# Three more places for wide weight slabs, and another order of the last two gate groups

## What was changed

Three more places hold wide slabs. SLOT_DEAD lies over k_t, dist and s_raw, and stays in the ring to the end; SLOT_WT (over wt) and SLOT_LOW (over the last part of the room of in_hi and in_lo) hold one slab each and then leave the ring. Six wide slabs instead of three are issued between the values' slabs. The gate's groups 2 and 3 are finished behind the last piece, group 3 in two halves; the square root's table is loaded ahead of the last squares; the product with g_final is taken before the norm is known, and the last scaling is shared by VectorE and ScalarE.

```diff
@@ -79,19 +79,25 @@
-SLOTS_FIRST, SLOTS = 3, 8
-SLOT_KEYS, SLOT_SUMS, SLOT_PAGES = 3, 4, 5
+SLOTS_FIRST, SLOTS = 3, 11
+SLOT_KEYS, SLOT_SUMS, SLOT_PAGES, SLOT_DEAD, SLOT_WT, SLOT_LOW = 3, 4, 5, 8, 9, 10
 PAGE_SLOTS_UNTIL = 40
 def wide_slots():
-    order = [SLOT_PAGES + 2, SLOT_PAGES, SLOT_PAGES + 1]
+    order = [SLOT_DEAD, SLOT_PAGES + 2, SLOT_PAGES, SLOT_PAGES + 1, SLOT_WT, SLOT_LOW]
     order += [(s - GV0) % SLOT_PAGES for s in range(OUT0 - SLOT_PAGES, OUT0)]
     held = list(order)
+    def ended(slot):
+        return slot in (SLOT_WT, SLOT_LOW) or (len(held) >= PAGE_SLOTS_UNTIL and slot in (SLOT_PAGES, SLOT_PAGES + 1))
     while len(held) < SLABS - OUT0:
         slot = held[-len(order)]
-        if len(held) >= PAGE_SLOTS_UNTIL and slot in (SLOT_PAGES, SLOT_PAGES + 1):
+        while ended(slot):
             order.remove(slot)
             slot = held[-len(order)]
         held.append(slot)
@@ -149,6 +155,9 @@
 WIDE = ([(OUT, j) for j in range(OUTS)] + [(UP, j) for j in range(UP_OUTS)] + [(DOWN, j) for j in range(OUTS)]
         + [(GATE, j) for j in range(OUTS)])
+LATE = len(WIDE) - 2
 PIECE_K = 2
 PIECES_PER_SLAB = SLAB_K // PIECE_K
 W_RING = 3
@@ -158,7 +167,7 @@
 PIECE = PIECE_K * BANK
 LAG = 11
+HALF_BANK = BANK // 2
 def wide_slab_list():
@@ -300,10 +309,12 @@
         page = r_pages.tensor("page", [P, RING, H * QK])
         wt = r_pages.tensor("wt", [P, SEQ // P, H, OWN])
         slot += [slot_pages.tensor(f"weight_slot_pages{i}", [P, KT * P]) for i in range(3)]
+        slot_wt = slot_pages.tensor("weight_slot_wt", [P, KT * P])
         wp = r_late.tensor("wp", [P, PKT, D])
         r_late.sub(4 * KT * P)
         relu = r_late.tensor("relu", [TO, 2, BANK])
         relu_sq = r_late.tensor("relu_sq", [TO, 2, BANK])
+        y_last = relu[:, 0, :]
         mix = top.tensor("mix", [P, KT, TO])
         h_map = top.sub(4 * KT * TO * 4)
         h_early, h_late = h_map.again(), h_map.again()
@@ -323,7 +334,13 @@
         for i in range(2):
             in_hi.append(h_late.tensor(f"in_hi{i}", [P, KT, TO], F32R))
             in_lo.append(h_late.tensor(f"in_lo{i}", [P, KT, TO], F32R))
+        slot_low = SbufMap(nc, h_late.at - 8 * KT * TO, h_late.at).tensor("weight_slot_low", [P, KT * P])
+        dead_map = top.again()
+        slot += [dead_map.tensor("weight_slot_dead", [P, KT * P]), slot_wt, slot_low]
         k_t = top.tensor("k_t", [P, 2, T])
+        dist = top.tensor("dist", [P, SEQ])
+        s_raw = top.tensor("s_raw", [P, NPG, 2 * H])
+        assert top.at >= dead_map.at
         w_hi = top.tensor("w_hi", [P, W_RING, PIECE], F32R)
         w_lo = top.tensor("w_lo", [P, W_RING, PIECE], F32R)
         ws_t = top.tensor("ws_t", [P, G, OWN])
@@ -352,7 +369,6 @@
         lam = top.tensor("lam", [P, 4])
         lam_dot = top.tensor("lam_dot", [P, 4])
         lam_sel = top.tensor("lam_sel", [P, P])
-        dist = top.tensor("dist", [P, SEQ])
         q_t = top.tensor("q_t", [P, H, TO])
         k_own = top.tensor("k_own", [P, H, TO])
         v_own = top.tensor("v_own", [P, H, TO])
@@ -365,7 +381,6 @@
         row0 = top.tensor("row0", [P, NPG], I32)
         rows = top.tensor("rows", [P, NPG], I32)
         key_bias = top.tensor("key_bias", [P, NPG, H])
-        s_raw = top.tensor("s_raw", [P, NPG, 2 * H])
         probs = top.tensor("probs", [P, NPG, 2 * H])
         mx_part = top.tensor("mx_part", [P, 2 * H])
         mx_col, mx_diag = mx_map.tensor("mx_col", [2 * H, 1]), mx_map.tensor("mx_diag", [2 * H, 2 * H])
@@ -388,7 +403,8 @@
         gv_s = top.tensor("gv_s", [P, G])
         p_own = top.tensor("p_own", [P, PKT, TO])
         scale_g = top.tensor("scale_g", [P, 1])
-        row_ss = top.tensor("row_ss", [TO, 3, OUTS])
+        row_ss = top.tensor("row_ss", [TO, 3, OUTS + 1])
         row_rs = top.tensor("row_rs", [TO, 3])
         acc = ctx.enter_context(nc.psum_tensor("acc", [P, ACC_BANKS, BANK], F32))
@@ -451,7 +467,7 @@
         turned_done, turned_scaled = sem("turned_done"), sem("turned_scaled")
         row_sum, row_root, row_ready = sem("row_sum"), sem("row_root"), sem("row_ready")
         sig_done, sig_used = sem("sig_done"), sem("sig_used")
-        y_ready = sem("y_ready")
+        y_gained, y_ready, y_ready_act = sem("y_gained"), sem("y_ready"), sem("y_ready_act")
         out_k, out_v, out_gv, out_y = sem("out_k"), sem("out_v"), sem("out_gv"), sem("out_y")
         block = ctx.enter_context(nc.Block())
@@ -503,6 +519,17 @@
                 elif slot_of(s) in (SLOT_KEYS, SLOT_SUMS):
                     sp.wait_ge(group_done, E_GV)
+                elif slot_of(s) == SLOT_DEAD:
+                    sp.wait_ge(own_kept, H)
+                    sp.wait_ge(s_left, H)
+                    sp.wait_ge(max_part, 1)
+                elif slot_of(s) == SLOT_WT:
+                    sp.wait_ge(group_done, E_V)
+                elif slot_of(s) == SLOT_LOW:
+                    sp.wait_ge(o_turned, 1)
                 elif slot_of(s) >= SLOT_PAGES:
                     sp.wait_ge(wlo_done, K_PIECES + PAGE_PLACE_ENDS[slot_of(s) - SLOT_PAGES] + 1)
@@ -520,20 +547,26 @@
                 slab(s)
                 if s % 3 == 2 and s // 3 < X_PARTS:
                     rest(s // 3)
-            for s in range(K0, V0 + 4):
+            for s in range(K0, V0 + 1):
                 slab(s)
             slab(OUT0)
+            for s in range(V0 + 1, V0 + 4):
+                slab(s)
             slab(OUT0 + 1)
+            slab(OUT0 + 2)
             slab(V0 + 4)
-            slab(OUT0 + 2)
+            slab(OUT0 + 3)
+            slab(OUT0 + 4)
             slab(V0 + 5)
+            slab(OUT0 + 5)
             slab(V0 + 6)
             slab(V0 + 7)
             sp.dma_start(p_own[:, :, :], t_in["p_own"]).then_inc(p_own_in, 16)
-            for s in range(OUT0 + 3, SLABS):
+            for s in range(OUT0 + 6, SLABS):
                 slab(s)
-                if s == OUT0 + 7:
+                if s == OUT0 + 10:
                     sp.wait_ge(group_done, GROUPS)
                     sp.dma_start(res[:, :], t_in["x_tok"]).then_inc(res_in, 16)
@@ -552,9 +585,10 @@
                     sp.wait_ge(attn_ready, NORMS)
                     sp.dma_start(g_final[:, :], t_in["g_final"].to_broadcast([TO, D])).then_inc(g_final_in, 16)
             for j in range(OUTS):
-                sp.wait_ge(y_ready, j + 1)
-                sp.dma_start(t_out["y"][:, j * BANK:(j + 1) * BANK], res[:, j * BANK:(j + 1) * BANK]
-                             ).then_inc(out_y, 16)
+                sp.wait_ge(y_ready_act if j % 2 else y_ready, j // 2 + 1)
+                sp.dma_start(t_out["y"][:, j * BANK:(j + 1) * BANK],
+                             y_last if j == OUTS - 1 else res[:, j * BANK:(j + 1) * BANK]).then_inc(out_y, 16)
             sp.wait_ge(out_y, 16 * OUTS)
             sp.wait_ge(out_k, 16)
             sp.wait_ge(out_v, 16)
@@ -1243,7 +1277,7 @@
                 if m == PARTS_AT:
                     mix_hi(2)
                 ended = ENDS_AT.get(m - 3)
-                if ended is not None and WIDE[ended][0] in (UP, GATE):
+                if ended is not None and WIDE[ended][0] in (UP, GATE) and ended < LATE:
                     what, j = WIDE[ended]
                     act.wait_ge(w_used, LAST_PIECE[ended] + 1)
                     if what == UP:
@@ -1260,7 +1294,7 @@
                         act.activation(sig[:, j % 2, :], acc[0:TO, wide_bank(ended), :], ACT.Sigmoid,
                                        scale=row_rs[:, 1:2]).then_inc(sig_done, 1)
                 ended = ENDS_AT.get(m - 5)
-                if ended is not None and WIDE[ended][0] != UP:
+                if ended is not None and WIDE[ended][0] != UP and ended < LATE:
                     squares(ended)
                 ended = ENDS_AT.get(m - 8)
                 if ended is not None and WIDE[ended][0] == UP:
@@ -1269,8 +1303,37 @@
                 if ended is not None and WIDE[ended][0] in (OUT, DOWN):
                     next_hi(ended)
                 ended = ENDS_AT.get(m - 9)
-                if ended is not None and WIDE[ended] in ((OUT, OUTS - 1), (DOWN, OUTS - 1), (GATE, OUTS - 1)):
+                if ended is not None and WIDE[ended] in ((OUT, OUTS - 1), (DOWN, OUTS - 1)):
                     row_norm((OUT, DOWN, GATE).index(WIDE[ended][0]))
+            j = OUTS - 2
+            act.wait_ge(sig_used, j - 1)
+            act.wait_ge(w_used, LAST_PIECE[LATE] + 1)
+            act.activation(sig[:, j % 2, :], acc[0:TO, wide_bank(LATE), :], ACT.Sigmoid, scale=row_rs[:, 1:2]
+                           ).then_inc(sig_done, 1)
+            squares(LATE)
+            act.wait_ge(sig_used, OUTS - 2)
+            act.wait_ge(w_used, PIECES)
+            for i in range(2):
+                cols = slice(i * HALF_BANK, (i + 1) * HALF_BANK)
+                act.activation(sig[:, (OUTS - 1) % 2, cols], acc[0:TO, wide_bank(len(WIDE) - 1), cols], ACT.Sigmoid,
+                               scale=row_rs[:, 1:2]).then_inc(sig_done, 1)
```

(68 more changed lines are left out.)

## What the kernel has to compute

```python
def trunk_layer(h, p_i, ...):
    z = rmsnorm(h, g_mix) @ w_in                      # 2048 -> 5120: q, k, v, u, v_g
    z_q, z_k, z_v, z_u, z_g = jnp.split(z, [...], axis=-1)
    o = rmsnorm(attend(q, k, v, lam), g_sub) * (1.0 - lam_init)
    sg = chunk_gate(gelu(z_u), rmsnorm(gelu(z_g), g_v), w_s, b_s)
    h = h + jnp.concatenate([attn_out, sg], axis=-1) @ w_out              # "out": 2048 x 2048
    h = h + jnp.square(jax.nn.relu(rmsnorm(h, g_ffn) @ w_up)) @ w_down    # "up", "down": 2048 x 8192, 8192 x 2048
    gate = jax.nn.sigmoid(rmsnorm(h, g_ple) @ w_ple_gate)                 # "gate": 2048 x 2048
    h = h + (p_i @ w_ple_proj) * gate
    return h, k, v, gv
...
y = rmsnorm(h, g_final)
```

## Where the time went without the edit

| | |
|---|---|
| median of 3 runs | 859.66 us (857.94 to 869.84) |
| the profiled execution's own time | 860.66 us |
| its span, slowest core | 858.9 us (all cores 846.8 to 858.9) |
| TensorE busy | 802.2 us (93%) |
| VectorE busy | 634.8 us (74%) |
| ScalarE busy | 465.7 us (54%) |
| transfers | 257.68 MB, mean 300 GB/s |

### Its profile

One profiled execution on the slowest core, in us unless ns is written; L12 is line 12 of the kernel. 1 busy time (PEld: TensorE's weight loads), 2 busy tenths in 40 slices (PEclk: granted clock), 3 DMA queues, 4 the chain that ended last, 5 costly groups with the idle time before them and its releaser, 6 DMA issues.

```text
span 858.9 us, 10727 instructions; the slowest of 8 cores (846.8 to 858.9 us)
## 1 busy us (share of the span) xinstructions
PE 802.2 (93%) x4241; PEld 533.3 (62%) x4241; DVE 634.8 (74%) x712; ACT 465.7 (54%) x548; POOL 132.7 (15%) x114
## 2 busy tenths in 40 slices
PE   4798999999999999899999979999999999999884
PEld 4798999999744469555555545555545455545442
DVE  3542688999666634789888858887878788777785
ACT  2321312112344422578787757777767667666774
POOL 2323432334345400000111010111000000000000
PEclk9989999999999999999999989999999999999998
DMA  8887995669996756999999999999999999999980
GB/s 235 276 263 260 323 286 194 221 199 319 337 343 246 272 216 239 324 329 340 343 346 325 339 333 340 345 337 335 344 347 340 328 345 346 338 330 346 344 302 26
DMA packets 42934, 257.68 MB, mean 300 GB/s; under 512 B 5006, under 2 KB 7182, under 8 KB 16642
## 3 DMA queue, kind: packets, MB, share of 16 engines
q1 hardware_dynamic: 33252, 222.47, 76.3%
q0 software_dynamic: 9632, 34.52, 12.5%
HBM read 255.90 MB, written 1.07 MB: 299 GB/s over the span
## 4 chain that ended last, share of the span: by engine, by line
PE 48%; DMA 23%; DVE 16%; ACT 7%; issue 5%; SPq 0%; ACTq 0%; DVEq 0%
PE acc L952 21%; DMA weight_slot<-wide 11%; PE acc L687 11%; PE acc L764 6%; DVE w_lo L1623 6%; ACT w_hi L1167 5%; DMA weight_slot_keys<-wide 3%; DMA weight_slot_pages<-wide 3%; PE acc L705 3%; DVE page L1440 3%; DMA weight_slot<-w_in 3%; DVE s_raw L1442 2%; PE ps_n L784 2%; PE ps_o L784 2%; DMA weight_slot_sums<-wide 2%
## 5 line engine op out<-in xcount | busy, mean ns | idle before, releaser
L1623 DVE TENSOR_TENSOR w_lo<-weight_slot,w_hi 128x1024 fp32r<-128x1024 f32 x150 | 183.4, 1239 | 41.8 <-ACT w_hi L1167 39.4
L1167 ACT ACTIVATE w_hi<-weight_slot 128x1024 fp32r<-128x1024 f32 x150 | 157.2, 1058 | 61.0 <-DMA weight_slot<-wide 32.7
L952 PE MATMUL acc<-w_hi,in_hi 128*65 128x512 f32 x384 | 154.9, 403 | 16.4 <-DVE w_lo L1623 15.1
L952 PE MATMUL acc<-w_hi,in_lo 128*65 128x512 f32 x384 | 151.9, 396 | 0.0
L952 PE MATMUL acc<-w_lo,in_hi 128*65 128x512 f32 x384 | 151.9, 395 | 0.0
L952 PE MATMUL acc<-w_hi,hid_hi 128*65 128x512 f32 x256 | 103.8, 405 | 8.1 <-DVE w_lo L1623 7.2
L687 PE MATMUL acc<-x_chunk,weight_slot 128*128 128x129 f32 x704 | 89.8, 292 | 18.3 <-DMA weight_slot<-w_in 16.7
L1623 DVE TENSOR_TENSOR w_lo<-weight_slot_pages,w_hi 128x1024 fp32r<-128x1024 f32 x72 | 89.8, 1260 | 17.6 <-ACT w_hi L1167 17.3
L687 PEld LDWEIGHTS acc<-x_chunk,weight_slot 128*128 128x128 f32 x704 | 88.3, 208 | 20.1 <-DVE x_chunk L1295 11.0
L952 PE MATMUL acc<-w_lo,hid_hi 128*65 128x512 f32 x256 | 100.7, 393 | 0.0
L952 PE MATMUL acc<-w_hi,hid_lo 128*65 128x512 f32 x256 | 100.7, 393 | 0.0
(11 more groups left out here) (255 smaller groups left out, 1130.1 us busy)
## 6 DMA issues: line engine op xcount, KB each, us to landing
weight_slot<-wide SPq DMA_DIRECT2D x75, 1024.0 KB
weight_slot_pages<-wide SPq DMA_DIRECT2D x36, 1024.0 KB, 13.3
weight_slot<-w_in SPq DMA_DIRECT2D x33, 1024.0 KB
weight_slot_keys<-wide SPq DMA_DIRECT2D x25, 1024.0 KB, 14.3
weight_slot_sums<-wide SPq DMA_DIRECT2D x24, 1024.0 KB, 14.8
x_raw<-x_rest SPq DMA_DIRECT2D x4, 770.0 KB, 12.4
weight_slot_keys<-w_in SPq DMA_DIRECT2D x3, 1024.0 KB, 7.2
weight_slot_sums<-w_in SPq DMA_DIRECT2D x3, 1024.0 KB, 7.6
```

The source lines that it names most:

```text
L952: ins = pe.matmul(acc[0:TO, bank, :], x[:, t, :], w[:, (V_PIECES + m) % W_RING, k * BANK:(k + 1) * BANK], start=(m == FIRST_PIECE[e] and k ...
L1167: act.activation(w_hi[:, m_all % W_RING, :], slot[slot_of(s)][:, at:at + PIECE], ACT.Copy).then_inc(whi_done, 1)
L1623: dve.tensor_tensor(w_lo[:, m_all % W_RING, :], slot[slot_of(s)][:, at:at + PIECE], w_hi[:, m_all % W_RING, :].bitcast(F32), ALU.subtract) ...
```

## Expected

Transfers were taken to pace the wide stage's later part at 340 GB/s, with a serial tail behind the last matmul. Places 3.1, gate 1.5 and tail 2.0 sum to 6.6 us of 859.66, so 853.0 us, range 847.0 to 858.0.

## On the chip

Run time went down by 0.74%.

The changed kernel takes 852.36 us (median), the kernel before beside it 858.24 us: ratio 0.9926, interval 0.9903 to 0.9949, so 6.4 us faster (4.4 to 8.3). The forecast was 853.0 us. In some executions of every kernel here the cores of one die run at a lower granted clock and the time is longer; the ratios leave these out, and three of the experiments have no ratio because of them.

What follows compares the result with a forecast made beforehand.

Steps and rivals of the forecast that it cites:

- The term for the places: Wide stage: three more slabs, 9.2 us of transfer, loaded early; the lead shrinks to about one slab, 3.1 us gained.
- the pause in the issues: Right behind 360 us: three issues from 360.10, the next at 368.45 us; two extra slabs in places not reused lead to it.
- the ring grow from eight places to nine for good: Wide slabs' places: two of three new ones are used once, so the lasting ring grows only from eight to nine slabs.
- the idle transfers of 300 to 340 us: Before the wide stage: transfers busy 0.65 of 40 us, so 14 us idle, where three slabs of 9.2 us fit.
- The gate's term: Gate's end: moving the third group's squares behind the pieces takes about 1.5 us of the gap between 841.7 and 844.35.
- The tail's term: Behind 848.75 us: hidden 1.28 us table load, halves, final products on two engines (1.4 us); 2.0 us taken for all.
- The forecast's way to a slower kernel: Values: issue queue waits for extra places, slabs land late, TensorE stalls over 6.6 us; near 863; slower by over 2%: 0.03.

## Afterwards

### Why the total was right and its terms were not

The forecast was 6.6 us faster and 6.4 were measured. The terms were 3.1 us from the three added places, 1.5 us from the gate, 2.0 us from the tail. That the sum came out is luck, as the errors partly cancelled.

**The main cause of the gain is the lead of the transfers.** In the wide stage (out, up and down) the weights come as slabs of 1 MB into places in SBUF. ScalarE and VectorE split each slab into a high and a low part for TensorE, and a place is free again once its slab is split. From 500 us to the last slabs the kernel is held to 340 GB/s, both before and after, so a slab that is in SBUF before the wide stage begins is 3.08 us off the end. The wide stage shrank by 7.7 us in the change, from 444.3 to 436.6 us, and by 7.7 us with the new places alone (442.4 us against 450.1 on another chip). With only the two places that hold one slab each, it shrank by 6.1 us (444.0 us). All of it comes late: counted from the first wide matmul, up to the wide slab of index 48 the splits start at the same time in both kernels, and from slab 70 to slab 144 each is split within 1.1 us of its landing. So TensorE's granted clock, which between 500 and 600 us was 0.97 before and 1.00 after on the slowest core, does not set the pace there.

**The term for the places was mis-sized, 3.1 us against 7.7.** The step that failed: since a slab is issued only when a split frees a place, and two of the three places aren't used again, the pause in the issues was taken as a pause in the transfers that eats two slabs of lead. The pause came, 8 us long, but a slab was landing 12 us after its issue in the kernel before, which at 3.08 us for one is a line of four. In the pause the line got shorter (7.6 us to landing), and the transfers lost only 1.3 us on average (share 0.92 to 1.00 from 352 to 380 us). The profile page of the kernel before could have told this. In its section on transfers the wide slabs take over four times one slab's own time from issue to landing:

```profile
weight_slot_pages<-wide SPq DMA_DIRECT2D x36, 1024.0 KB, 13.3
weight_slot_keys<-wide SPq DMA_DIRECT2D x25, 1024.0 KB, 14.3
```

A lasting bigger ring wasn't needed for it: with the two places used once and a ring as before, 6.1 of their 6.2 us arrived. Nor did the ring grow from eight places to nine for good, as the forecast had it: in both kernels two more places leave it once 40 wide slabs are placed, which makes it six and seven for the longer part.

**Of the three slabs' 9.2 us, some 1.5 us did not arrive, and why stays open.** A candidate is the second pause, at slab 40, where two places leave the ring at once. It lasted 9.2 us, a slab landed 8.9 us after its issue, and the share of the transfers fell to 0.77 and 0.69 on the slowest core. But with the first wide slab loaded later the same pause came (share 0.84 to 0.99 from 435 to 460 us), and the wide stage was 9.9 us shorter. No run kept those two places from leaving together, and each of these stages is from one execution, in which the eight cores differ by 3.5 to 8.9 us.

**A cost was left out.** The first wide slab is issued at 224 us, in the middle of the gathers of value pages, and took 21 to 22 us to land. In the three profiles with that early load the stage ahead of the values, in which TensorE sums over the gathered pages, had a median of 90.2, 92.2 and 91.6 us; in the five without it 89.0 to 89.7, the changed kernel with that load issued later among them (89.7). So 1 to 2.5 us are lost there. The forecast put all three slabs into the idle transfers of 300 to 340 us, and the first of them wasn't loaded there. Whether the load moved later makes the whole faster than the change is not shown: 8.6 us against 6.4, with intervals that overlap. The Trainium skill, "DMA: Bandwidth & Descriptors", section "Queues, rings and completion order", says that each transfer engine goes round between its queues, a packet at a time. The trace agrees as far as it shows: slab and gathers stand in two queues, and with the slab in one of them the longest gather in the other went from 16.2 to 20.8 us on core 0. That the turns of the queues are the reason no run shows.

**The gate's term was nearly right.** 1.5 us forecast for the split that waited for a square, 1.2 us measured in the change, 0.8 in a kernel with the new end alone.

**The tail's term was too big, 2.0 us against 1.2.** Four products of 0.7 us in a row did become two on each engine, and the scaling shrank from 2.7 to 1.4 us. But two things took part of it back. The sum of the gate's third group, which the change puts behind the last piece, ended at 839.60 us, when TensorE was nearly done, and its square held the last group's sigmoid until 840.35. And from the last scaling to the end of the span passed 3.2 us instead of 2.7. The table load of 1.28 us did not leave the chain; it runs beside VectorE's products and sums of 1.6 us, so it is partly hidden. The Trainium skill, "ScalarE: Activation LUTs", section "What ACT_TABLE_LOAD costs", gives about 1283 ns for the load itself, the same for every set; the trace has 1.28 us here. The new end without the new places made the whole 1.0 us faster (0 to 2.2).

So the errors went opposite ways: 4.6 us too little for the lead, against 1.1 us too much for gate and tail and 1.2 us of cost that was left out. The medians of the stages sum to 7.7 + 1.2 + 1.2 - 1.2 = 8.9 us, and the time shows 6.4 (4.4 to 8.3). The stages are those of one execution of each kernel, and these two, 860.66 and 850.78 us, are 9.9 us apart, more than the kernels are over all executions. So the sum of the stages is on the high side. How much of the 2.5 us this explains, and what the rest is, stays open.

The forecast's way to a slower kernel, waits for the new places that delay the values, did not happen: the values' stage has 32.0 and 31.9 us.

### What to carry to other kernels

Before a pause in issues is counted as a pause in transfers, read the time from issue to landing: divided by one transfer's own time it is the length of the line. Here a pause of 8 us against 12 us to landing cost 1.3 us of transfer time, and one of 9.2 us against 8.9 left the transfers idle. A place that is used only once can then be worth a whole slab (6.1 us for two of 3.08 us here), as long as the kernel is paced by its transfers behind it. Put the early load where the transfers are really idle; among gathers that a stage waits for it can lengthen that stage.

### What the runs showed of the hardware

A 1 MB slab issued among indirect gathers took 22.4 us to land (core 0), behind another slab that took 17.7 us, while two equal ones issued at 298 and 303 us took 5.2 and 4.8 (slowest core); the gathers' longest time rose with it, from 16.2 to 20.8 us on core 0. In the profiles without that slab it reached 18.7 us on single cores. The same program's wide stage took 444.3 us on one chip and 447.8 us on another, in one execution each, at an unchanged gate stage (56.8) and tail (10.1): what differs between these two is the stage that its transfers pace. A table load of 1.28 us was followed by the next activation 0.02 us later.
